# Two-layer hybrid backbone in fp32 halves: a later branch sum, an eviction in thirds, and a reordered weight copy

**Profiler page.** The page is one execution under the profiler, slowest core; times in us unless marked ns, Lnnn a source line. Parts: engine busy times, 40 slices in busy tenths (PEclk is TensorE's granted clock), DMA queues, the critical chain, the costliest instruction groups (busy, mean ns, idle before and its releaser), DMA issues.

```text
span 1595.2 us, 21112 instructions
## 1 busy us (share of the span) xinstructions
PE 1528.0 (96%) x7607; PEld 1222.4 (77%) x7607; DVE 1055.0 (66%) x1406; ACT 911.3 (57%) x1271; POOL 518.1 (32%) x263
## 2 busy tenths in 40 slices
PE   6999999989997899999999999999999889999998
PEld 4678878877865788888877788777777678888886
DVE  2327666773345799899952367577534569999997
ACT  3344444434344688888844353544353558888884
POOL 1444554334531211111134556444445231111111
PEclk9999999999999999999999999999999999999999
DMA  9765342244449999999986653422454489999998
GB/s 357 249 234 188 116 132 93 93 137 155 142 169 345 327 393 375 364 368 380 372 245 213 211 171 119 133 89 84 146 175 133 139 288 376 382 370 362 380 376 259
DMA packets 157078, 384.41 MB, mean 241 GB/s; under 512 B 24127, under 2 KB 29825, under 8 KB 156468
## 3 DMA queue, kind: packets, MB, share of 16 engines
q1 hardware_dynamic: 122560, 324.54, 57.0%
q10 hardware_dynamic: 23828, 40.79, 7.2%
q0 software_dynamic: 10592, 17.78, 3.6%
HBM read 380.88 MB, written 27.96 MB: 256 GB/s over the span
## 4 chain that ended last, share of the span: by engine, by line
PE 75%; DVE 9%; DMA 9%; ACT 3%; issue 2%; POOL 1%; SPq 0%; ACTq 0%; DVEq 0%; POOLq 0%
PE ps L620 61%; PE ps L629 5%; DVE wxl L2498 4%; DMA raw<-w_e_down 3%; DMA raw<-w_e_up 3%; PE ps L654 2%; PE ps L913 2%; ACT wxh L1808 1%; DMA raw<-w_mod 1%; PE ps L941 1%; PE ps L1213 1%; DMA raw<-w_e_gate 1%; PE ps L634 1%; DVE merged L2308 1%; DMA xg<-h_rows,slot_index 1%
## 5 line engine op out<-in xcount | busy, mean ns | idle before, releaser
L1941 POOL TENSOR_TENSOR wl<-raw,wh 128x1024 fp32r<-128x1024 f32 x168 | 414.6, 2472 | 492.5 <-ACT wh L1298 475.5
L2498 DVE TENSOR_TENSOR wxl<-raw,wxh 128x1024 fp32r<-128x1024 f32 x384 | 455.4, 1220 | 57.4 <-ACT wxh L1808 53.7
L1808 ACT ACTIVATE wxh<-raw 128x1024 fp32r<-128x1024 f32 x384 | 401.7, 1059 | 109.5 <-DMA raw<-w_e_gate 45.4
L620 PE MATMUL ps<-wxh,xeT 128*128 128x512 f32 x1024 | 342.6, 401 | 7.7 <-DVE wxl L2498 7.3
L620 PE MATMUL ps<-wh,hTh 128*128 128x512 f32 x720 | 293.5, 408 | 6.0 <-ACT vv L1523 3.3
L1298 ACT ACTIVATE wh<-raw 128x1024 fp32r<-128x1024 f32 x168 | 176.7, 1055 | 206.1 <-PE ps L620 188.9
L620 PE MATMUL ps<-wl,hTh 128*128 128x512 f32 x720 | 283.2, 393 | 0.0
L620 PE MATMUL ps<-wh,hTl 128*128 128x512 f32 x720 | 283.1, 393 | 0.0
L620 PEld LDWEIGHTS ps<-wxh,xeT 128*128 128x128 f32 x1024 | 194.6, 190 | 51.5 <-issue 8.2
L620 PE MATMUL ps<-wxl,xeT 128*128 128x512 f32 x512 | 201.2, 393 | 0.0
L620 PEld LDWEIGHTS ps<-wh,hTh 128*128 128x128 f32 x720 | 136.9, 190 | 46.3 <-issue 16.3
(11 more groups left out here) (298 smaller groups left out, 2098.6 us busy)
## 6 DMA issues: line engine op xcount, KB each, us to landing
raw<-w_e_gate SPq DMA_DIRECT2D x128, 512.0 KB, 6.5
raw<-w_e_up SPq DMA_DIRECT2D x128, 512.0 KB, 5.8
raw<-w_e_down SPq DMA_DIRECT2D x128, 512.0 KB, 5.6
raw<-w_in SPq DMA_DIRECT2D x120, 512.0 KB, 3.6
own<-w_mod ACTq DMA_DIRECT2D x27, 1024.0 KB, 7.5
raw<-w_mod SPq DMA_DIRECT2D x36, 512.0 KB, 5.7
raw<-w_br_b SPq DMA_DIRECT2D x16, 512.0 KB, 3.7
raw<-w_out SPq DMA_DIRECT2D x16, 512.0 KB, 3.7
```

The costliest lines, as they stand in the source:

```text
L620: ins = pe.matmul(out, act_hl[i], w_hl[j], start=start and n == 0, stop=stop and n == 2)
L1808: act.activation(wxh[:, q % RING_MOE, :, :], raw[:, place, :, :], ACT.Copy).then_inc(sem("hi_done"), 1)
L1941: pool.tensor_tensor(wl[:, p % RING, :, :], raw[:, PAIR_CHUNK[p] % RAW, :, :], wh[:, p % RING, :, :].bitcast(F32), ALU.subtract).then_inc( ...
L2498: dve.tensor_tensor(wxl[:, q % RING_MOE, :, :], raw[:, expert_chunk(l, 0, q)[0], :, :], wxh[:, q % RING_MOE, :, :].bitcast(F32), ALU.subtr ...
```

**Old kernel.**

| what | value |
|---|---|
| median of 3 runs | 1604.25 us (1600.43 to 1607.84) |
| profiled execution | 1597.1 us, span 1595.2 us, granted TensorE clock 0.989 |
| TensorE (PE) busy | 1528.0 us, 96% |
| VectorE (DVE) busy | 1055.0 us, 66% |
| ScalarE (ACT) busy | 911.3 us, 57% |
| GpSimd (POOL) busy | 518.1 us, 32% |
| mean of one wh copy (L1298) | 1055 ns |
| mean of one low part on GpSimd (L1941) | 2472 ns |
| TensorE's waits in layer 1, 1000 to 1250 us | 2.5 (e_odd), 1.7 (kT), 1.6 (vv), 1.5 (mT) and 0.2 us |

**Reference program.**

```python
h = rms_norm(x, lp['norm1_w']) * (1 + scale1) + shift1
z = h @ lp['w_in']                       # 1024 x 7680, gates included
u_a, v_a, q, k, v, f_in, g = jnp.split(z, ...)
y_a = chunk_gmlp(u_a, v_a, ...)
o = diff_attention(q, keys, vals, lam)   # 8 heads
y_b = (rms_norm(o, lp['subln_w']) * (1 - lam_init)).reshape(B, L, B_WIDTH)
y_c = fourier_mix(f_in)
gs = jax.nn.sigmoid(g.reshape(B, L, N_BRANCHES, D))
merged = (gs[:, :, 0] * (y_a @ lp['w_br_a']) + gs[:, :, 1] * (y_b @ lp['w_br_b'])
          + gs[:, :, 2] * (y_c @ lp['w_br_c']))
x = x + gate1 * (merged @ lp['w_out'])
h2 = rms_norm(x, lp['norm2_w']) * (1 + scale2) + shift2
x = x + gate2 * grouped_moe(h2, ...)     # 16 experts, top 2 of one group
```

**Change tried.** Four edits in the dense stage. (1) `merge` of the two halves of branch c no longer ends with the addition into `merged`; that addition is issued one head later (after heads 5 and 7 instead of 4 and 6), at the place where a merge would stand. Branch a needs no addition, and branch b keeps its own. (2) The last w_in block leaves PSUM in three activations, one per token tile, each with its own increment, instead of one. (3) TensorE's next use of these banks waits tile by tile; the other waits for that block now wait for all three. (4) ScalarE makes the high parts of merged rows 4 to 7 before the high part of weight pair 81 of the stage (the first w_out pair of the second half), not after it.

```diff
@@ -193,7 +193,7 @@
     full_even=KD // 2, full_odd=KD // 2, hT_hi=KD, hT_ready=KD,
     tile_turned=2 * NT, tile_front=NT + 1, tile_back=NT - 1, tok_acc=1, back_acc=2 * NT, row_copied=2 * NT,
     aux_ready=AUX_ROUNDS, aux_free=AUX_ROUNDS,
-    in_evac=N_IN, gate_evac=3 * 6, br_evac=3 * 6, out_evac=2,
+    in_evac=N_IN + 2, gate_evac=3 * 6, br_evac=3 * 6, out_evac=2,
     v_sumsq=1, v_meansq=1, v_root=1, vn_done=1, ya_tok=1, ya_hi=4, ya_ready=4,
     odd_copied=4, yc_full=4, yc_hi=4, yc_ready=4,
     qk_sumsq=6, qk_summed=6, qk_meansq=2, qk_root=2, qk_normed=1, rope_ready=1,
@@ -716,7 +716,9 @@
 
             def bank_free(prev, t):
 
-                if prev < FIRST_BR:
+                if prev == N_IN - 1:
+                    pe.wait_ge(sem("in_evac"), at("in_evac", l, N_IN + t))
+                elif prev < FIRST_BR:
                     pe.wait_ge(sem("in_evac"), at("in_evac", l, prev + 1))
                 elif prev in GATE_USES:
                     pe.wait_ge(sem("gate_evac"), at("gate_evac", l, 3 * GATE_USES.index(prev) + t + 1))
@@ -961,7 +963,7 @@
                 turn_second(h)
                 pump(1)
                 if h == 0:
-                    pe.wait_ge(sem("in_evac"), at("in_evac", l, N_IN))
+                    pe.wait_ge(sem("in_evac"), at("in_evac", l, N_IN + 2))
                 values(h)
 
             pump(3)
@@ -1518,6 +1520,9 @@
                         ins = act.activation(qk[:, h0:h0 + 4, s, t, :],
                                              ps[:, base + t, :].rearrange("p (h d) -> p h d", h=4), ACT.Copy)
                     ins.then_inc(sem("in_evac"), 1)
+                elif u == N_IN - 1:
+                    for t in range(NT):
+                        act.activation(vv[:, t, W:2 * W], ps[:, base + t, :], ACT.Copy).then_inc(sem("in_evac"), 1)
                 else:
                     c = (which - 6) * W
                     act.activation(vv[:, :, c:c + W], src, ACT.Copy).then_inc(sem("in_evac"), 1)
@@ -1628,7 +1633,7 @@
             hi_to(38)
             evac(N_IN - 1)
             hi_to(39)
-            act.wait_ge(sem("in_evac"), at("in_evac", l, N_IN))
+            act.wait_ge(sem("in_evac"), at("in_evac", l, N_IN + 2))
             act.dma_start(io["new_v"][0, bass.ds(l, 1), :, :, :].rearrange("a s h d -> s (a h) d"),
                           vv[:, 0, :].rearrange("p (h d) -> p h d", h=HEADS)).then_inc(sem("kv_out"), 16)
             act.wait_ge(sem("qk_normed"), at("qk_normed", l, 1))
@@ -1737,9 +1742,10 @@
             hi_to(n + 14)
             for k in range(4):
                 split_hi(mT[:, 0, k, :], R_MERGED + k, "mT_hi", k, scale=0.5)
-            hi_to(n + 18)
+            hi_to(n + 17)
             for k in range(4, KD):
                 split_hi(mT[:, 0, k, :], R_MERGED + k, "mT_hi", k, scale=0.5)
+            hi_to(n + 18)
             if l + 1 < DEPTH:
                 own_load(l + 1, 0)
                 own_load(l + 1, 1, (0,))
@@ -2289,12 +2295,16 @@
             some(k_steps, 16)
 
 
+            def merge_sum(n):
+
+                m = merged[:, :, n % 2 * W:(n % 2 + 1) * W]
+                dve.tensor_tensor(m, m, (gs_last if n == 5 else gs)[:, :, :], ALU.add).then_inc(sem("merged_done"), 1)
+
             def merge(n):
 
                 base = bank_of(BR_USES[n])
                 gates_of = gs_last if n == 5 else gs
                 half = n % 2
-                m = merged[:, :, half * W:(half + 1) * W]
                 dve.wait_ge(sem("pair_used"), use_end(l, BR_USES[n]))
                 dve.wait_ge(sem("gate_evac"), at("gate_evac", l, 3 * n + 3))
                 for t in range(NT):
@@ -2304,8 +2314,8 @@
                 dve.wait_ge(sem("br_evac"), at("br_evac", l, 3 * n + 3))
                 if n < 2:
                     dve.sem_inc(sem("merged_done"), 1)
-                else:
-                    dve.tensor_tensor(m, m, gates_of[:, :, :], ALU.add).then_inc(sem("merged_done"), 1)
+                elif n > 3:
+                    merge_sum(n)
 
             def copy_k(h):
 
@@ -2350,6 +2360,8 @@
                     maxima(h + 1)
                 if h % 2 == 0 and h < HEADS - 1:
                     merge(h // 2)
+                elif h // 2 > 1:
+                    merge_sum(h // 2)
                 dve.wait_ge(sem("o_acc"), at("o_acc", l, h + 1))
                 dve.tensor_copy(qk[:, h, 0, :, :], ps[:, 3, 0:T].rearrange("p (t d) -> p t d", t=NT)
                                 ).then_inc(sem("o_copied"), 1)
```

**Forecast.** TensorE was taken to bound the dense stage. Waits saved of 1.7 + 2.1 + 0.9 + 0.8 = 5.5 us a layer, 11 us for both, led from 1604.25 us to a predicted 1593.5 us, range 1588 to 1600.

**Outcome.** The changed kernel takes 1586.89 us (median of 4 runs, 1586.0 to 1592.39), the kernel before 1605.12 us beside it (4 runs). Applied to the 1604.25 us that the forecast started from, the ratio gives 1588.2 us, the lower edge of the range. The direction was right, the gain was taken too small.

What follows compares the result with a forecast made beforehand.

Steps and rivals of the forecast that it cites:

- The four waits: TensorE's waits in the dense stage, 1.7, 2.5, 1.6 and 1.5 us per layer; forecast to shrink by 5.5 us a layer.
- TensorE bounds the dense stage and stands still in four places per layer: Dense stage: TensorE waits for others only four times per layer, 1.7, 2.5, 1.6 and 1.5 us; the change touches all.
- The addition after head 4: Ahead of the key copy TensorE awaits; moved behind head 5 into VectorE's idle time, all of 1.7 us a layer goes.
- The addition after head 6: Took 3.30 us ahead of the e_odd product TensorE awaits for 2.5 us; moving it gains 1.8 to 2.5, say 2.1.
- a hold-up of about 1.5 us would move to the next VectorE instruction: In the addition after head 6: about 1.5 us, probably held up by GpSimd, may fall on the next VectorE instruction.
- The last w_in block in thirds: Evacuation of 1.46 us; TensorE then needs only its first third, 0.5 to 0.6 us, so 0.9 of 1.6 us goes.
- The high parts of merged rows ahead of a weight copy: Merged splits no longer stand behind a wh copy of 1.06 us, so 0.8 of the 1.5 us wait goes.
- the gain passes through the expert stages: DMA-bound experts: later weight loads are released by TensorE's progress, so the 11 us for both layers should pass through.
- The way to the other side: GpSimd hold-ups hit small VectorE instructions, expert loads return the rest: 3 us a layer or less, 1598 to 1602; same 0.22.

**Why the change gained, and why the forecast was too small.**

The main cause: on the chain that sets the end, the addition of a merged half stood ahead of VectorE work that TensorE waited for. Issued one head later it lies in VectorE's idle time. With the two additions alone moved, the kernel was 11.8 us faster (7.5 to 16), and its two dense stretches (in each layer from the start of the last four w_in pairs to the start of the last six w_out pairs) were together 11.2 us shorter in the trace. The whole change gave 14.3 us in these stretches and 16 us (12 to 20) on the whole; the eviction in thirds and the reordered weight copy have the smaller part, 2.8 us.

The four waits shrank by 5.5 us a layer in all, as forecast. That the sum came out to the tenth is partly luck: one wait shrank by 0.2 us more than forecast and two by 0.1 us less. (1604.25 less 11 is 1593.25, not 1593.5, which changes nothing.)

**That TensorE bounds the dense stage and stands still in four places per layer: right.** Each of the four waits shrank, and nothing new took its place. Two short waits stayed as they were: 0.9 us for the modulation columns at the start of layer 0's stage and 0.2 us among the merged rows.

**The addition after head 4, 1.7 us a layer: right.** TensorE's wait on the key copy went from 1.7 us to nothing, and between two kernels that differ in this addition alone the stretch differs by 1.8 us (247.25 and 245.46). VectorE's key copy came sooner by more than the addition. Before, and then after:

```profile
318.24 2.00 DVE L2334 TENSOR_TENSOR er<-er,lam 128x1 f32<-128x1 f32 x1
...
321.26 0.68 DVE L2313 COPY kT<-ps 128x512 f32<-128x512 f32 x1
```

```profile
319.24 0.68 DVE L2323 COPY kT<-ps 128x512 f32<-128x512 f32 x1
...
320.03 1.69 DVE L2344 TENSOR_TENSOR er<-er,lam 128x1 f32<-128x1 f32 x1
```

Counted from the start of the products of the merge (313.99 and 315.46 us), the key copy moved from 7.3 to 3.8 us, 3.5 us sooner: 1.7 for the addition, and 1.8 because the one-column product that lasts until GpSimd's subtraction ends stood ahead of the copy before and stands behind it now. The forecast did not count this; it changed nothing, as the addition's time alone is about the wait of 1.7 us.

**The addition after head 6, 2.1 us a layer: the step that was mis-sized.** It was worth 3.9 us. The forecast counted the wait (2.5 us) less a hold-up of VectorE by GpSimd. The wait did shrink by 2.3 us, from 2.5 to 0.2. What was left out is what the wait did to the clock: in the trace before, the granted clock was 0.50 (the lower level, 1.2 GHz) from 358.5 to 361.7 us, right after TensorE had stood still for 2.52 us, and matmuls started every 0.43 us instead of every 0.23. That cost another 1.5 us a layer. It is shown in both directions. With this one addition put back into the changed kernel, the stretch was 3.9 us longer in each layer, with the 2.5 us wait and a clock of 0.51 behind it. With matmuls on dummy data run through most of the wait in the kernel before, which brings nothing sooner, the clock stayed at 1.00 and the stretch became 1.5 us shorter (247.2 instead of 248.7 us). (The time of the whole kernel does not resolve these 3 us: it became 1.6 us less, -2 to 6.) The Trainium skill, "TensorE: Matmul & The Clock Gate", Part 1, says that a clock gate throttles a TensorE that has been idle to 1.2 GHz and that activity lets it back to 2.4 GHz; the trace agrees, with granted clocks of 0.50 and 1.00. The slow matmuls stand in the trace before, in TensorE's timeline right behind the longest wait, so this term could have been priced.

**That a hold-up of about 1.5 us would move to the next VectorE instruction: partly.** Before, the addition started at 352.27 us and took 3.30 us instead of 1.76, while GpSimd worked until 353.96 us. After, a one-column VectorE product that takes 0.16 us elsewhere took 1.03 us and ended at 353.66 us, when GpSimd's instruction ended as well:

```profile
351.25 2.41 POOL L1947 TENSOR_TENSOR wl<-raw,wh 128x1024 fp32r<-128x1024 f32 x1 [1.40 <-ACT wh L1300]
```

So 0.9 us of hold-up stayed on the path. The wait shrank by 2.3 us all the same, within the 1.8 to 2.5 us that had been allowed. The Trainium skill, "GPSIMD Engine Reference", section 1, says that GpSimd shares its SBUF interfaces with VectorE and that instructions with two SBUF inputs meet contention. The addition and the one-column product both have two, so the trace agrees as far as ends that coincide can show it; no run took GpSimd's instruction away.

**The last w_in block in thirds, 0.9 us a layer: right to 0.1 us.** TensorE's wait for its eviction fell from 1.6 to 0.8 us, since it needs only the first of three pieces:

```profile
214.36 0.60 ACT vv L1525
```

Before, the whole block took 1.46 us at this place.

**The high parts of merged rows ahead of a weight copy, 0.8 us a layer: right to 0.1 us.** The wait for the turned merged rows fell from 1.5 to 0.8 us and the chain by 0.7 us. The copy that now comes later delayed nothing. The thirds and this reorder together, without the moved additions, made the stretch 1.4 us a layer shorter, where 1.7 were forecast; no run took them one by one.

**That the gain passes through the expert stages: it holds within the intervals.** The whole-kernel gains (16, 11.8, 4.8 and 6.6 us) all hold the gains of the dense stretches (14.3, 11.2, 2.8 and 6.4 us) in their intervals. Two single profiles are a poor measure of this: the profiled spans differ by 4.6 us only (1595.2 and 1590.6), and the profiled execution of the changed kernel was the slowest of its four (1592.39 us, the others 1586.0 to 1587.5). In the profiled execution after the change the part up to the last w_in pairs of layer 0 was 2.3 us slower, the part from the end of the last w_out pairs to layer 1's first pairs 3.8 us (365.6 against 361.8 us) and that behind layer 1's dense stage 2.7 us, and the rest lies in layer 1's first pairs. Such differences look like those of single executions: over the seven profiled kernels that part took between 360.6 and 365.6 us, and the shortest is the changed kernel with the addition after head 6 put back. So the profiles neither show nor exclude a loss of a few us in the expert stages; that the gain passes rests on the intervals.

**The way to the other side**, small VectorE instructions held up and the expert loads giving the rest back, did not come: 0.9 us of hold-up and no loss that the intervals show. Whether the 1.7 us by which the whole gained more than the stretches is real stays open; the interval is 12 to 20 us. One possible source is small: with 16 dummy matmuls in the kernel before, the profile showed a slow spell behind the 1.5 us wait on the merged rows too, in one of two layers, for 1.6 us. The change cuts that wait to 0.8 us.

**What to carry to other kernels.**

Price a wait of TensorE together with the matmuls behind it: read their spacing and the granted clock, since here a wait of 2.5 us cost another 1.5 us behind it. Where VectorE runs a fixed order on TensorE's path, move work that nobody needs yet, such as an accumulation into a result read much later, behind the next thing that TensorE waits for. An eviction that frees several banks is worth splitting when the next user needs only the first.

**What the runs showed of the hardware.**

- Behind a stop of 2.5 us the granted clock was 0.50 to 0.52 for about 3 us, although TensorE had worked without a pause for some 6 us before it. This holds in both layers of the three kernels that have this stop; with the addition after head 6 put back, the clock in layer 0 fell only 0.7 us after the work had resumed. Stops of 1.7 us (for the key copy) and 1.6 us (for the last w_in block) in layer 0 of the kernel before left it at 1.00. So did two stops of 1.5 and 0.2 us close together, but in one layer of the kernel with 16 dummy matmuls they were followed by a slow spell (0.57 from 444 to 448 us).
- A matmul of the identity in plain fp32 (128 by 128) ran as two records and took 0.22 us in a row (16 of them 3.57 us), against 0.11 us for a transpose (six in 0.66 us).
- A VectorE product on one column took 1.0 to 2.05 us instead of 0.16 us where GpSimd was in the middle of a subtraction of 128x1024 (2.4 us), and the two ended together: at 320.24 and 320.22 us and at 339.31 and 339.31 us in the kernel before, at 353.66 and 353.66 us in the changed one.
